# Square sums by wide ScalarE squares and VectorE additions instead of GpSimd; input pieces issued on ScalarE's queue

## What was changed

ScalarE issues the inputs on its own DMA queue, in nine pieces (one tile, one tile, then seven of two tiles), ahead of its computing. SyncE's queue carries the weights and, once the seventh piece has landed, the table. The squares are made in place in `x_st`, four tiles at a time, once the tiles have been split. VectorE adds them: three additions of four tiles each, one of two, one of one, with weight splits between them. The part of chunk 0 is now split behind the first x tile. GpSimd's 16 instructions are gone, and its first three DMAs wait for the end of the sum.

```diff
--- before.py
+++ after.py
@@ -107,6 +107,10 @@
     return [NEG, 0.0, LN2, LN3][n]
 
 
+X_PIECES = [(0, 1), (1, 2), (2, 4), (4, 6), (6, 8), (8, 10), (10, 12), (12, 14), (14, 16)]
+X_PIECE_OF = {k: i for i, (a, b) in enumerate(X_PIECES) for k in range(a, b)}
+
+
 TABLE = {}
 _at = 0
 for _name, _w in (("ident", P), ("after", P), ("sixteenth", P), ("upto_own", MINE), ("after_own", MINE), ("chunk_own", 3),
@@ -262,7 +266,6 @@
 
 
         x_st = area(KT, TW, base=0)
-        sq = area(2, TW)
         ss = area(TW)
 
         kT = area(HA, TA, base=0)
@@ -321,7 +324,7 @@
         consts_in = sem("consts_in")
         gains_in = sem("gains_in")
         ready = sem("ones_ready")
-        x_in = [sem(f"x_in{i}") for i in range(8)]
+        x_in = [sem(f"x_in{i}") for i in range(len(X_PIECES))]
         sq_done = sem("squares_done")
         ss_done = sem("squares_added")
         xhi_done = sem("x_high_done")
@@ -647,13 +650,10 @@
         @block.sync
         def _(sp):
             sp.dma_start(gcol, gains).then_inc(gains_in, 16)
-            load(sp, 0, (0,))
-            for i in range(8):
-                sp.dma_start(x_st[:, 2 * i:2 * i + 2, :], xT_in[:, 2 * i:2 * i + 2, :]).then_inc(x_in[i], 16)
-                if i == 0:
-                    load(sp, 0, (1,))
-                if i in (2, 5):
-                    load(sp, 1 if i == 2 else 2)
+            load(sp, 0)
+            load(sp, 1)
+            load(sp, 2)
+            sp.wait_ge(x_in[6], 16)
             sp.dma_start(tab, table).then_inc(consts_in, 16)
             for i in range(3, AT["kc", 1]):
                 load(sp, i)
@@ -689,17 +689,10 @@
 
         @block.gpsimd
         def _(pool):
+            pool.wait_ge(ss_done, 5)
             pool.dma_start(wp, w_pool).then_inc(pl_in, 16)
             pool.dma_start(ups[:, :, 0:PBUF], hist).then_inc(pl_in, 16)
             pool.dma_start(o_old, pool_old).then_inc(old_out, 16)
-            for k in range(KT):
-                pool.wait_ge(sq_done, k + 1)
-                if k == 0:
-                    pool.tensor_copy(ss, sq[:, 0]).then_inc(ss_done, 1)
-                else:
-                    pool.wait_ge(ss_done, k)
-                    pool.tensor_tensor(ss, ss, sq[:, k % 2], ALU.add).then_inc(ss_done, 1)
-
             pool.wait_ge(xlo_done, KT)
             pool.tensor_tensor(x_whole, x_hi[:, :, TK:TA].bitcast(F32), x_lo[:, :, TK:TA].bitcast(F32),
                                ALU.add).then_inc(whole_done, 1)
@@ -783,7 +776,7 @@
             def square_sums():
                 pe.wait_ge(ready, 2)
                 pe.wait_ge(consts_in, 16)
-                pe.wait_ge(ss_done, KT)
+                pe.wait_ge(ss_done, 5)
                 for half in range(2):
                     pe.matmul(psum[:, 6 + half, 0:HALF], C("sixteenth"), ss[:, HALF * half:HALF * half + HALF], start=True, stop=True)
                 for t, (a, n) in enumerate(SCALE_TILES):
@@ -1187,24 +1180,28 @@
 
         @block.scalar
         def _(act):
-            def square(k):
-                if k >= 2:
-                    act.wait_ge(ss_done, k - 1)
-                act.activation(sq[:, k % 2], x_st[:, k, :], ACT.Square).then_inc(sq_done, 1)
-
-            high_part(act, 0, 0)
+            for i, (a, b) in enumerate(X_PIECES):
+                act.dma_start(x_st[:, a:b, :], xT_in[:, a:b, :]).then_inc(x_in[i], 16)
+
+            def square(g):
+
+                act.wait_ge(xlo_done, 4 * g + 4)
+                act.activation(x_st[:, 4 * g:4 * g + 4, :], x_st[:, 4 * g:4 * g + 4, :], ACT.Square).then_inc(sq_done, 1)
+
             act.wait_ge(gains_in, 16)
             for k in range(KT):
-                act.wait_ge(x_in[k // 2], 16)
+                act.wait_ge(x_in[X_PIECE_OF[k]], 16)
                 act.activation(x_hi[:, k, 0:TW], x_st[:, k, :], ACT.Copy, scale=gcol[:, k:k + 1]).then_inc(xhi_done, 1)
-                if k >= 2:
-                    square(k - 2)
-                if k == 1:
-                    high_part(act, 0, 1)
-                if k in (5, 11):
+                if k in (0, 1):
+                    high_part(act, 0, k)
+                if k in (5, 9):
                     split_high(act, 1 if k == 5 else 2)
-            for k in range(KT - 2, KT):
-                square(k)
+                if k == 13:
+                    square(0)
+            square(1)
+            split_high(act, 3)
+            square(2)
+            square(3)
             split_high(act, 5)
 
             act.wait_ge(sums_done, 1)
@@ -1438,15 +1435,27 @@
             dve.wait_ge(gains_in, 16)
 
 
-            low_part(dve, 0, 0)
             for k in range(KT):
                 dve.wait_ge(xhi_done, k + 1)
                 dve.scalar_tensor_tensor(out=x_lo[:, k, :], in0=x_st[:, k, :], scalar=gcol[:, k:k + 1], in1=x_hi[:, k, 0:TW].bitcast(F32),
                                          op0=ALU.mult, op1=ALU.subtract).then_inc(xlo_done, 1)
-                if k == 1:
-                    low_part(dve, 0, 1)
-                if k in (5, 11):
+                if k in (0, 1):
+                    low_part(dve, 0, k)
+                if k in (5, 9):
                     split_low(dve, 1 if k == 5 else 2)
+
+            four = x_st[:, 0:4, :]
+            dve.wait_ge(sq_done, 2)
+            dve.tensor_tensor(four, four, x_st[:, 4:8, :], ALU.add).then_inc(ss_done, 1)
+            split_low(dve, 3)
+            for g in (2, 3):
+                dve.wait_ge(sq_done, g + 1)
+                dve.wait_ge(ss_done, g - 1)
+                dve.tensor_tensor(four, four, x_st[:, 4 * g:4 * g + 4, :], ALU.add).then_inc(ss_done, 1)
+            dve.wait_ge(ss_done, 3)
+            dve.tensor_tensor(x_st[:, 0:2, :], x_st[:, 0:2, :], x_st[:, 2:4, :], ALU.add).then_inc(ss_done, 1)
+            dve.wait_ge(ss_done, 4)
+            dve.tensor_tensor(ss, x_st[:, 0, :], x_st[:, 1, :], ALU.add).then_inc(ss_done, 1)
             split_low(dve, 5)
 
             dve.wait_ge(rms_done, 4)
```

## The program it belongs to

```python
def rmsnorm(x, g):
    xf = x.astype(jnp.float32)
    y = xf * lax.rsqrt(jnp.mean(xf * xf, axis=-1, keepdims=True) + EPS)
    return (y * g.astype(jnp.float32)).astype(x.dtype)

h = rmsnorm(x, norm1_g)
proj = jnp.einsum('btd,de->bte', h, w_in)
```

## The kernel as it stood

| | before |
|---|---|
| time, median of 3 executions | 846.4 us (846.2, 846.4 and 848.83) |
| profiled execution, span of the slowest core (core 7) | 846.2 us (equal to the lowest of the timed executions) |
| spans of the 8 cores | 840.8 to 846.2 us |
| granted TensorE clock, mean of a core | 0.990 to 0.996 |
| busy: TensorE, VectorE, ScalarE, GpSimd | 95%, 62%, 54%, 9% |
| DMA | 215.32 MB, 254 GB/s over the span |
| chain that ended last | TensorE 63%, DMA 25%, VectorE 5%, ScalarE 3%, GpSimd 2% |
| TensorE's waits for the splits of the inputs (line 1444) | 12.6 us in two waits, the longest 10.2 us at the start |

### Profiler output for the unedited kernel

One profiled execution on the slowest core, in us unless ns is written; L12 is line 12 of the kernel. 1 busy time (PEld: TensorE's weight loads), 2 busy tenths in 40 slices (PEclk: granted clock), 3 DMA queues, 4 the chain that ended last, 5 costly groups with the idle time before them and its releaser, 6 DMA issues.

```text
span 846.2 us, 10169 instructions; the slowest of 8 cores (840.8 to 846.2 us)
## 1 busy us (share of the span) xinstructions
PE 804.1 (95%) x4334; PEld 579.8 (69%) x4334; DVE 522.9 (62%) x362; ACT 455.2 (54%) x395; POOL 76.6 (9%) x99
## 2 busy tenths in 40 slices
PE   4899999999999999999999999999999998999995
PEld 3899988887889778786665666666655554555553
DVE  4973434423433216236787888888877777777786
ACT  5632333413334207345668777777666566656666
POOL 3920000011000115300002000000000000000001
PEclk9999999999999999999999999999999999999999
DMA  8744165264533454798999999999999999999991
GB/s 263 246 144 152 73 224 206 102 234 143 183 112 95 161 166 133 246 305 219 281 341 330 341 343 344 335 332 343 344 338 339 338 344 344 333 340 347 343 314 58
DMA packets 34683, 215.32 MB, mean 254 GB/s; under 512 B 4973, under 2 KB 5022, under 8 KB 15550
## 3 DMA queue, kind: packets, MB, share of 16 engines
q1 hardware_dynamic: 32270, 204.22, 71.6%
q0 software_dynamic: 2368, 10.46, 4.4%
HBM read 212.89 MB, written 1.78 MB: 254 GB/s over the span
## 4 chain that ended last, share of the span: by engine, by line
PE 63%; DMA 25%; DVE 5%; ACT 3%; POOL 2%; issue 1%; SPq 0%; DVEq 0%; ACTq 0%; POOLq 0%
PE psum L572 17%; PE psum L574 16%; PE psum L573 16%; DMA pooling_memory<-in_w_down 10%; DMA pooling_memory<-in_w_up 6%; PE psum L631 6%; DMA pooling_memory<-in_w_gate 6%; DVE w_lo L549 2%; DVE inputs_split L1444 2%; PE psum L593 2%; DMA general<-in_xT 1%; ACT w_hi L544 1%; PE psum L830 1%; DMA general<-in_cache_kT 1%; PE psum L1088 1%
## 5 line engine op out<-in xcount | busy, mean ns | idle before, releaser
L549 DVE TENSOR_TENSOR w_lo<-w_raw,w_hi 128x1536 fp32r<-128x1536 f32 (+4 forms) x76 | 141.4, 1867 | 152.1 <-ACT w_hi L544 151.8
L544 ACT ACTIVATE w_hi<-w_raw 128x1536 fp32r<-128x1536 f32 (+4 forms) x76 | 116.0, 1533 | 150.3 <-PE psum L574 81.5
L572 PE MATMUL psum<-w_hi,inputs_split 128*128 128x384 f32 (+4 forms) x432 | 149.6, 346 | 0.3 <-ACT general L1227 0.3
L573 PE MATMUL psum<-w_hi,inputs_split 128*128 128x384 f32 (+4 forms) x432 | 144.4, 334 | 0.0
L574 PE MATMUL psum<-w_lo,inputs_split 128*128 128x384 f32 (+4 forms) x432 | 144.3, 334 | 0.0
L572 PE MATMUL psum<-w_hi,mix_split 128*72 128x512 f32 x264 | 106.1, 402 | 5.3 <-DVE w_lo L549 3.7
L573 PE MATMUL psum<-w_hi,mix_split 128*72 128x512 f32 x264 | 104.5, 396 | 0.0
L574 PE MATMUL psum<-w_lo,mix_split 128*72 128x512 f32 x264 | 104.4, 395 | 0.0
L572 PEld LDWEIGHTS psum<-w_hi,inputs_split 128*128 128x128 f32 (+2 forms) x432 | 77.2, 179 | 21.3 <-issue 19.5
L631 PE MATMUL psum<-inputs_split,w_hi 128*128 128x260 f32 x384 | 65.2, 294 | 15.8 <-DVE inputs_split L1444 12.6
L573 PEld LDWEIGHTS psum<-w_hi,inputs_split 128*128 128x128 f32 (+2 forms) x432 | 77.3, 179 | 2.3 <-issue 0.2
(11 more groups left out here) (249 smaller groups left out, 1221.7 us busy)
## 6 DMA issues: line engine op xcount, KB each, us to landing
w_raw<-in_w SPq DMA_DIRECT2D x47, 768.0 KB, 5.4
w_raw<-in_w_gate SPq DMA_DIRECT2D x10, 1024.0 KB, 14.6
w_raw_low_place<-in_w_gate SPq DMA_DIRECT2D x9, 1024.0 KB, 20.1
w_raw_high_place<-in_w_up SPq DMA_DIRECT2D x9, 1024.0 KB, 20.8
w_raw_low_place<-in_w_up SPq DMA_DIRECT2D x9, 1024.0 KB, 23.1
w_raw_high_place<-in_w_down SPq DMA_DIRECT2D x9, 1024.0 KB, 26.7
w_raw_low_place<-in_w_down SPq DMA_DIRECT2D x9, 1024.0 KB, 26.3
w_raw_high_place<-in_w_gate SPq DMA_DIRECT2D x8, 1024.0 KB, 25.2
```

The source lines that it names most:

```text
L544: act.activation(w_hi[split_slot(i)][:, x], raw[raw_slot(i)][:, x], ACT.Copy).then_inc(whi_done, 1)
L549: dve.tensor_tensor(w_lo[split_slot(i)][:, x], raw[raw_slot(i)][:, x], w_hi[split_slot(i)][:, x].bitcast(F32), ALU.subtract).then_inc(wlo_ ...
L572: pe.matmul(out, a_hi_, b_hi_, start=first, stop=False, skip_group_check=True)
L573: pe.matmul(out, a_lo_, b_hi_, start=False, stop=False, skip_group_check=True)
```

## A guess before measuring

The prediction took VectorE's feeding of TensorE to bound the first 57 us and DMA the FFN at the end. Gains of 3.2 + 1.5 + 2.6 + 2 - 1.5 = 7.8 us gave 838.6 us, range 834.5 to 843 us.

## On the chip

New time over old: 0.9891, so faster.

The changed kernel takes 838.02 us (median of 4 executions, 837.4 to 839.01) against 846.61 us before (4 executions, 846.2 to 848.83): ratio 0.9891, 95% interval 0.9875 to 0.9907. The medians are 8.6 us apart (their quotient is 0.9899, inside the interval). The profiled execution took 839.01 us; its slowest core spans 837.2 us, and the eight cores span 829.8 to 837.2 us (median 834.8 us, before 842.5 us).

A forecast was written before the change was run, and what follows sets the result against it.

The forecast's parts named there:

- The main cause: First 57 us: VectorE feeds TensorE, and an x tile's split takes 1.80 us while GpSimd adds squares, 0.78 us just before.
- 3.2 us wait for weight chunk 2: While GpSimd adds squares, VectorE is late with weight chunk 2 and TensorE stands still for 3.21 us; counted as 3.2 us.
- its slow restart: After the chunk 2 wait TensorE does 16 matmuls at 0.216 us each, against 0.12 at full clock; 1.5 us to gain.
- the first wait: Between 10.0 and 15.5 us TensorE waits for the second input piece and chunk 0's second half; 2.6 us idle.
- a charge of 1.5: At the start, 1.5 us subtracted for nine issues ahead of ScalarE's computing and DMA shared with the weights.
- the second slow start: TensorE's slow matmuls tied to the idle time between 10.0 and 15.5 us; put at 1.5 to 2 us, summed as 2.
- an earlier start is a gain by itself: At the kernel's start, the 2.6 us idle time and 2 us slow start were counted in full in the sum.
- the start stays near 10.2 us: Start of the kernel: left at 10.2 us, with 1.5 us charged.
- the additions take about 10 us: VectorE's new additions, behind the splits: about 10 us, estimated from 8040 elements where 536 take 0.78 us.
- the sum is ready near 40 us: Additions and wide squares, behind the splits, end near 40 us, before TensorE reaches the square sums near 43 us.
- the gain is carried to the end: From 58 us on TensorE is busy without a gap; the DMA-bound FFN moves as a whole, keeping the 7.8 us.

## Looking back

### Why the prediction was right, and where a step of it failed

The forecast was 838.6 us, and the kernel took 838.0 us. The main cause was named in it and is shown. GpSimd's 15 additions of 128x536, 28.4 us long, stretched each of VectorE's splits by about 1.1 us (tile 0.77 to 1.82 us, chunk 1.76 to 2.89 us), and VectorE feeds TensorE in the first 57 us. Making only these additions narrow (8 columns) in the kernel before gave a ratio to it of 0.9927. Putting 15 additions that nobody waits for back on GpSimd in the changed kernel took all of the gain away (1.0007). The stretching goes both ways, as when two engines take turns: GpSimd's addition took 1.64 us, and 2.68 us beside a weight chunk.

The moment at which TensorE starts to spread the sum of squares is the mark below: 53.1 us before the change, 45.2 us after it (medians of the eight cores). Point by point:

- That the 3.2 us wait for weight chunk 2 and its slow restart would go, 4.7 us together: right. With only the squares and their additions changed, the split of chunk 2 moved and all DMAs as before, TensorE reached the mark 4.7 us earlier (48.4 instead of 53.1 us).
- That smaller input pieces on a second queue shorten the first wait, counted as 2.6 us and a slow start of 2 us less a charge of 1.5, together 3.1: the size came out (3.2 us were gained beyond the squares, 48.4 to 45.2 us), but this is the step that failed in its cause, and that the size fitted was luck. With the pieces and the queue alone the kernel was not faster (ratio 1.0014), and TensorE's first wait grew to between 3 and 5.5 us on seven cores. What made it pay is a part of the change that the prediction passed over: GpSimd's first three DMAs, 300 KB together, stand behind the sum now. With only these put back at the start of the changed kernel, the second half of chunk 0 came at 14.4 instead of 11.0 us, and the ratio to the kernel before was 0.9957 instead of 0.9891. What putting them off would bring without the new queue was not tried.
- That the second slow start would go whole, 2 us: only on six of the eight cores. On the slowest core and one more TensorE still waited 1.0 to 1.2 us and did 29 and 30 matmuls from 13.5 to 20 us, where the others did 43 to 53; these two came to the mark last, at 46.6 and 46.5 us.
- That an earlier start is a gain by itself: not so in the kernel before. There three of the eight cores began 3 us later than the rest (13.5 to 14.0 us instead of 10.2 to 10.8), without that first wait, and reached the mark only 0.5 us after the others (medians 53.3 and 52.8 us). VectorE set the time there. Only once it is fast does an earlier start count.
- That the start stays near 10.2 us in spite of nine issues on ScalarE: right, it was 10.4 us (median of the cores). The issues and the table load hold ScalarE until 7.8 us on the slowest core, and a first piece of one tile instead of two makes up for it.
- That the additions take about 10 us and the sum is ready near 40 us, 3 us ahead of TensorE: the additions took 9.3 us. (Scaled from a tile's 0.78 us by elements, as the prediction has it, they would come to 11.7 us and not 10; they took less, 2.39 us for four tiles.) But the sum came at 45.3 us on the slowest core. The load of chunk 3 is issued there only at 23.0 us, behind the table of 1294 KB, and ScalarE waits 3.5 us for it before it can make the last squares; that the order of the two loads is to blame was not tried. On three cores TensorE waited 0.4 to 0.95 us for the sum, and on a fourth it came 0.2 us ahead of TensorE: half of the cores had no slack left. On the slowest it came 1.3 us ahead (TensorE at 46.6 us).
- That the gain is carried to the end: right. 7.9 us at the mark, 7.7 us in the median span of the cores. The FFN is bound by DMA in both (314 and 316 GB/s) and moved as a whole.

Moving the split of chunk 2 two tiles forward, which is in the change as well, is worth nothing by itself: done alone in the kernel before, the ratio was 1.001 and the wait came back at chunk 3.

### What to carry to other kernels

When a profile shows one VectorE instruction at two durations, look at what GpSimd does beside the longer one, even where nothing waits for GpSimd, and compare two widths: the same extra time on both points to waits for whole instructions, and GpSimd's own durations should then follow VectorE's widths (here 1.64 and 2.68 us). Small DMAs that nobody needs soon belong behind the loads that the first matmuls wait for. An idle gap counts as a gain only once the engine that set the pace behind it is fast enough.

### What the hardware showed unexpectedly

With three DMAs of GpSimd's (300 KB) at the start instead of behind the sum, the second half of chunk 0 came 3.4 us later (14.4 instead of 11.0 us, medians of the cores on two chips). On a third chip it came at 11.8 us with them put off and at 15.3 us with them first, though these two kernels differ in the squares and additions as well. Their bytes alone would take about 1.2 us at the 250 GB/s of that stretch, an estimate from the changed kernel's window from 5 to 10 us (246 GB/s). The Trainium skill (DMA: Bandwidth & Descriptors, Queues, rings and completion order) says that a DMA engine takes turns between the queues that have work, a packet at a time; a third queue would then take a share from the weights' queue while it lasts. The direction agrees with the runs (11.0 to 14.4 us), but which of the three DMAs costs the rest, and whether it is their number of packets, was not tried and stays open. So does what putting them off would bring with the inputs still on SyncE's queue.
